# Row scales ahead of evictions, three blocks transposed between the first units, and an exponential moved to the value stage

## The diff under test

The chains of `row_inverse` move: the first ahead of all evictions of unscaled blocks, with ScalarE's root for it ahead of the squares of block 2. Blocks 1 and 2 are transposed unscaled between the units 0 and 1, and block 3 in the middle of unit 1; VectorE evicts all three after `split_lo(1, 1)`. Block 1 goes to the PSUM buffer 2 and block 2 to buffer 3. The scaling of block 2 is shared by ScalarE and GpSimd, and that of block 3 is cut into two halves. The lower bound's exponential on ScalarE and the steps on VectorE that need it move to the beginning of the value stage, with a table set preloaded that holds the logarithm and the exponential.

```diff
+        def x_bank(c):
+            return ps[(0, 2, 3, 2)[c]]
...
         @block.gpsimd
-            for c in range(2):
-                if c == 0:
-                    pool.wait_ge(n1["inv"], 6)
-                pool.tensor_scalar(z_rows[:, c, :], x_rows[:, c, :], first_scale(c + 1), 1.0, ALU.mult, ALU.mult)\
+            for c in range(3):
+                lo = 0 if c < 2 else D // 2
+                if c != 1:
+                    pool.wait_ge(n1["inv"], (6, 0, 12)[c])
+                pool.tensor_scalar(z_rows[:, c, lo:], x_rows[:, c, lo:], first_scale(c + 1), 1.0, ALU.mult, ALU.mult)\
                     .then_inc(n1["rows_pool"], 1)
...
         @block.scalar
             row_squares(1)
+            row_root(0, 3, 0)
             row_squares(2)
-            row_root(0, 3, 0)
             row_squares(3)
             row_root(3, 2, 6)
             split_hi(0, 0)
             act.wait_ge(n1["inv"], 12)
-            act.activation(z_rows[:, 2, :], x_rows[:, 2, :], ACT.Identity, scale=first_scale(3))\
+            act.activation(z_rows[:, 2, 0:D // 2], x_rows[:, 2, 0:D // 2], ACT.Identity, scale=first_scale(3))\
...
             split_hi(1, 1)
             act.wait_ge(const_loaded, 16)
-            act.wait_ge(lb_step, 3)
-            act.activation(lbc[:, 2:4, :], lbc[:, 0:2, :], ACT.Exp).then_inc(lb_step, 1)
...
             n = UNITS["v"]
+            act.preload_act_table_set("natural_log_exp_and_others")
+            act.wait_ge(lb_step, 3)
+            act.activation(lbc[:, 2:4, :], lbc[:, 0:2, :], ACT.Exp).then_inc(lb_step, 1)
             split_hi(n + 2, 0)
...
         @block.vector
+            row_inverse(0, 3, 0, 3)
             copied(0)
-            copied(1)
-            row_inverse(0, 3, 0, 3)
-            copied(2)
             dve.wait_ge(n1["meta_wide"], 1)
...
             row_inverse(3, 2, 6, 5)
             dve.wait_ge(n1["inv"], 12)
-            dve.tensor_scalar(z_rows[:, 3, :], x_rows[:, 3, :], first_scale(4), 1.0, ALU.mult, ALU.mult)\
-               .then_inc(n1["rows_dve"], 1)
+            for lo in (0, D // 2):
+                dve.tensor_scalar(z_rows[:, 3, lo:lo + D // 2], x_rows[:, 3, lo:lo + D // 2], first_scale(4), 1.0,
+                                  ALU.mult, ALU.mult).then_inc(n1["rows_dve"], 1)
             split_lo(0, 0)
...
             split_lo(1, 1)
-            copied(3)
+            for c in range(1, CHUNKS):
+                copied(c)
             dve.wait_ge(const_loaded, 16)
             # three steps of the lower bound stay here; the six behind the exponential move to the value stage
...
         @block.tensor
-            for c in range(3):
-                pe.wait_ge(x_loaded[c], 16)
-                x_turn(c)
+            pe.wait_ge(x_loaded[0], 16)
+            x_turn(0)
             pe.wait_ge(n1["inv"], 6)
             pe.wait_ge(x_copied, 1)
             pe.matmul(ps[0][:, 0, 0:META], first_scale(0, META).to_broadcast([META, P]), ident[0:META, 0:META],
                       start=True, stop=True).then_inc(n1["meta_wide"], 1)
-            pe.wait_ge(x_copied, 3)
...
-            pe.wait_ge(n1["rows_act"], 1)
-            pe.wait_ge(n1["rows_dve"], 1)
             for k in range(6):
+                if k == 0:
+                    pe.wait_ge(n1["rows_act"], 1)
+                elif k == 4:
+                    pe.wait_ge(n1["rows_pool"], 3)
+                if k % 4 == 0:
+                    pe.wait_ge(n1["rows_dve"], 1 + k // 4)
                 z_turn(k, 2)
                 z_turn(k, 3).then_inc(n1["turned"], 1)
...
+            def turn_two():
+                x_turn(1)
+                x_turn(2)
+
+            def turn_last():
+                pe.wait_ge(x_copied, 2)
+                x_turn(3)
-            gemm("qf", T1, HEADS, z_hi, z_lo, KD, first_tile, None, lambda: x_turn(3))
+            gemm("qf", T1, HEADS, z_hi, z_lo, KD, first_tile, None, turn_two, turn_last)
```

More of the change, by code:

```diff
@@ L1202, in copied @@
                 dve.tensor_copy(H[:, :, META + c * P:META + (c + 1) * P],
-                                ps[2 if c == 3 else c][:, :, :].rearrange("p b (k t) -> p (b k) t", k=4))\
+                                x_bank(c)[:, :, :].rearrange("p b (k t) -> p (b k) t", k=4))\
                    .then_inc(x_copied, 1)
@@ L1258, in _ @@
             dve.tensor_tensor(lbc[:, 1, :], lb1, lbc[:, 2, :], ALU.subtract).then_inc(lb_step, 1)
[L1259 to L1270, removed]
             def norm_inverse(s, tokens):
@@ L1338, in _ @@
             n = UNITS["v"]
+            dve.wait_ge(lb_step, 4)
+            dve.tensor_tensor(lbc[:, 0, :], lbc[:, 2, :], lbc[:, 3, :], ALU.add).then_inc(lb_step, 1)
+            dve.wait_ge(lb_step, 5)
+            dve.reciprocal(lbc[:, 1, :], lbc[:, 0, :]).then_inc(lb_step, 1)
+            dve.wait_ge(lb_step, 6)
+            dve.tensor_tensor(lbc[:, 0, :], lbc[:, 2, :], lbc[:, 1, :], ALU.mult).then_inc(lb_step, 1)
+            dve.wait_ge(lb_step, 7)
+            dve.tensor_scalar(lbc[:, 1, :], lbc[:, 0, :], -1.0, 1.0, ALU.mult, ALU.add).then_inc(lb_step, 1)
+            dve.tensor_scalar(lbc[:, 2, :], lbc[:, 0, :], 1.0, -1.0, ALU.mult, ALU.add).then_inc(lb_step, 1)
+            dve.tensor_tensor(lbc[:, 4, :], par[:, pc["final_g"]:pc["final_g"] + KD],
+                              par[:, pc["mix_g"]:pc["mix_g"] + KD], ALU.mult).then_inc(lb_step, 1)
             split_lo(n + 2, 0)
+            dve.wait_ge(lb_step, 10)
             keys(0)
@@ L1961, in x_turn @@
                 for k in range(KD):
-                    x = pe.transpose(ps[2 if c == 3 else c][:, k // 4, k % 4 * P:(k % 4 + 1) * P],
+                    x = pe.transpose(x_bank(c)[:, k // 4, k % 4 * P:(k % 4 + 1) * P],
                                      x_rows[:, c, k * P:(k + 1) * P], ident)
```

## What the kernel has to compute

```
def rmsnorm(x, g):
    y = x * lax.rsqrt(jnp.mean(x * x, axis=-1, keepdims=True) + EPS)
    return y * g

h = jnp.concatenate([meta, x], axis=1)                    # 16 + 512 tokens
lb_all = jnp.cumsum(softmax(lb_logits, axis=0), axis=0)   # the lower bound of the forget gate
z = rmsnorm(h, norm1_g)
proj = z @ w_in                                           # q, f, i, og, pin, ga, gb
f = lb + (1 - lb) * sigmoid(f_logit)                      # in hgrn2_mixer
h = h + mix @ w_out                                       # the unscaled h is needed again here
```

## Where the time went without the edit

| | |
|---|---|
| median of 3 runs | 2104.51 us (2104.12 to 2259.88) |
| the profiled execution | 2103.05 us, span 2101.2 us |
| TensorE busy | 2068.2 us, 98% |
| VectorE busy | 1066.3 us, 51% |
| ScalarE busy | 845.7 us, 40% |
| ScalarE's table load for the lower bound's exponential; the exponential; the load behind it | 1.28; 0.22; 1.28 us |
| one block of eight transposes at the full clock (weight loads) | 0.90 us |
| low part of one weight unit on VectorE (`split_lo`) | 1.22 us |
| VectorE's product with the sigmoid, which frees unit 0's buffer | 0.71 us |
| ScalarE idle before its first weight unit of the value stage | 5.36 us |
| VectorE idle before its first weight unit of the value stage | 5.25 us |
| TensorE's waits in the first 200 us: meta tokens' load; before unit 2; row scales; block load; GpSimd's scaled rows; ScalarE's scaled rows; first z_lo | 3.8; 2.6; 1.5; 1.2; 0.9; 0.8; 0.6 us |

### One profiled run, no edit

One profiled execution on the slowest core, in us unless ns is written; L12 is line 12 of the kernel. 1 busy time (PEld: TensorE's weight loads), 2 busy tenths in 40 slices (PEclk: granted clock), 3 DMA queues, 4 the chain that ended last, 5 costly groups with the idle time before them and its releaser, 6 DMA issues.

```text
span 2101.2 us, 32292 instructions
## 1 busy us (share of the span) xinstructions
PE 2068.2 (98%) x11899; PEld 1798.9 (86%) x11899; DVE 1066.3 (51%) x1788; ACT 845.7 (40%) x1323; POOL 189.4 (9%) x176
## 2 busy tenths in 40 slices
PE   7999999999999999999999999999999999999998
PEld 7999999999988888888888888888888888888887
DVE  4224777555652666546654433444435654433443
ACT  5534444543222544445733222334435643322333
POOL 0003000110110000101000000110104001100100
PEclk9999999999999999999999999999999999999999
DMA  4322111123333333331023332333322033333332
GB/s 129 104 85 80 41 41 41 55 87 92 96 98 109 90 90 107 94 110 51 1 61 99 91 105 85 99 105 96 90 81 73 3 90 90 102 99 87 93 99 81
DMA packets 321919, 174.98 MB, mean 83 GB/s; under 512 B 6560, under 2 KB 319136, under 8 KB 321840
## 3 DMA queue, kind: packets, MB, share of 16 engines
q1 hardware_dynamic: 321840, 173.92, 28.4%
HBM read 171.80 MB, written 2.10 MB: 83 GB/s over the span
## 4 chain that ended last, share of the span: by engine, by line
PE 68%; DVE 1%; issue 1%; ACT 0%; POOL 0%; POOLq 0%; DVEq 0%; ACTq 0%
PE ps L1901 38%; PE ps L1907 19%; PE ps L2396 3%; PE ps L2420 3%; PE ps L2376 2%; PE ps L2405 2%; PE ps L2346 0%; PE ps L2454 0%; PE ps L2017 0%; ACT w_hi L711 0%; PE ps L2259 0%; DVE w_lo L1192 0%; PE ps L2007 0%; PE ps L2312 0%; PE ps L2333 0%
## 5 line engine op out<-in xcount | busy, mean ns | idle before, releaser
L1192 DVE TENSOR_TENSOR w_lo<-raw,w_hi 128x1024 fp32r<-128x1024 f32 (+2 forms) x298 | 383.9, 1289 | 520.1 <-ACT w_hi L711 518.8
L1901 PE MATMUL ps<-z_hi,w_hi 128*128 128x512 f32 (+2 forms) x2128 | 643.5, 343 | 4.1 <-ACT w_hi L711 2.6
L1901 PE MATMUL ps<-z_lo,w_hi 128*128 128x512 f32 (+2 forms) x2128 | 634.5, 338 | 0.0
L711 ACT ACTIVATE w_hi<-raw 128x1024 fp32r<-128x1024 f32 (+2 forms) x298 | 328.4, 1102 | 465.5 <-PE ps L1907 417.1
L1907 PE MATMUL ps<-z_hi,w_lo 128*128 128x512 f32 (+2 forms) x2128 | 443.8, 339 | 0.0
L1901 PEld LDWEIGHTS ps<-z_hi,w_hi 128*128 128x128 f32 x2128 | 366.3, 188 | 56.0 <-issue 4.5
L1901 PEld LDWEIGHTS ps<-z_lo,w_hi 128*128 128x128 f32 x2128 | 365.1, 188 | 44.8
L1907 PEld LDWEIGHTS ps<-z_hi,w_lo 128*128 128x128 f32 x2128 | 344.2, 188 | 45.2
L1901 PE MATMUL ps<-g_hi,w_hi 128*128 128x512 f32 (+1 forms) x539 | 209.4, 390 | 0.5 <-POOL g_lo L643 0.5
L1901 PE MATMUL ps<-g_lo,w_hi 128*128 128x512 f32 (+1 forms) x539 | 208.8, 389 | 0.0
L643 POOL TENSOR_TENSOR g_lo<-gv,g_hi 128x512 f32 x66 | 85.7, 1298 | 1082.6 <-ACT g_hi L1048 1082.6
(11 more groups left out here) (311 smaller groups left out, 2334.2 us busy)
## 6 DMA issues: line engine op xcount, KB each, us to landing
raw<-w_gate_up SPq DMA_DIRECT2D x88, 512.0 KB, 3.7
raw<-w_down SPq DMA_DIRECT2D x48, 704.0 KB, 4.3
raw<-w_in SPq DMA_DIRECT2D x44, 512.0 KB, 3.7
raw<-w_up SPq DMA_DIRECT2D x44, 512.0 KB, 3.7
raw<-w_out SPq DMA_DIRECT2D x24, 512.0 KB, 3.7
raw<-w_in_b SPq DMA_DIRECT2D x14, 512.0 KB, 3.6
raw<-w_in_a SPq DMA_DIRECT2D x12, 512.0 KB, 3.6
raw<-w_branch SPq DMA_DIRECT2D x8, 512.0 KB, 3.7
```

Of the source, the lines that this page charges most:

```text
L711: act.activation(w_hi[s][:, 0:width], raw[s][:, 0:width], ACT.Copy).then_inc(hi_done, 1)
L1192: dve.tensor_tensor(w_lo[s][:, 0:width], raw[s][:, 0:width], w_hi[s][:, 0:width].bitcast(F32), ALU.subtract).then_inc(lo_done, 1)
L1901: pe.matmul(out, w_hi[s][:, w0 + k * P:w0 + (k + 1) * P], rhs[:, lo:lo + width], start=a, stop=False)
```

## Timing with the edit

Change in run time: -0.20%.

| | median | against before |
|---|---|---|
| before | 2103.6 us (20 runs) | |
| the change | 2098.8 us (20 runs) | ratio 0.9980, 95% interval 0.9973 to 0.9987 |
| profiled execution | 2098.21 us, span 2096.4 us | span 4.8 us less than 2101.2 us |

The kernel became faster by 0.2%, some 4.2 us by the ratio (2.7 to 5.7 us). The forecast started from the median of three executions, 2104.51 us; over twenty it is 2103.6 us, so 0.9 us of the distance was in the starting point. Two executions far above all others (2259.88 and 4072.37 us), both of the kernel before, are left out of the ratio.

What follows compares the result with a forecast made beforehand. TensorE was busy for 98% of the span, so only its idle time at the two touched places could move the end. Minus 2.5 us at the start, 0 in the first units and 0 in the value stage gave 2102.0 us, range 2099.8 to 2105.0.

Steps and rivals of the forecast that it cites:

- The first product 2.5 us earlier through the chains: Kernel start: earlier row-scale chains and split scaling let the first product begin at about 16.9 instead of 19.37 us.
- Nothing gained or lost from the first unit to the third: First units: added transposes and the exponential's leaving balance, 9.56 us to the third unit against 9.5 before; 0 us.
- the low clock of the kernel before was taken to cost nothing: Kernel start: clock noted at 0.50 from 14 to 16 us before the change, with no term for it in the sum.
- strongest way to the other side: Start: longer thin stretch brings low clock into first unit, second wait grows; 3.5 us given back, 2105.5 us; no own chance.
- The moved exponential free in the value stage: Value stage: ScalarE and VectorE have 5 us of idle time for the moved steps; 0 us.

Runs made afterwards that it cites:

- the four of its variants: Changed kernel with the bound's exponential put back (2106.31 us), third unit delayed by spare VectorE products (2104.29 us), or two or four spare transpose blocks (2100.97, 2102.05 us).
- the second: The changed kernel, unaltered, measured again against the kernel before on another chip: 2099.13 us, ratio 0.9983 (0.9974 to 0.9992).

## Looking back

### Why the prediction was wrong

The main cause of the measured gain is that the lower bound's exponential, with two table loads of 1.28 us each and a wait for VectorE in front of it, left ScalarE's queue ahead of the third weight unit. Moved alone, in the kernel before, it gave 3.1 of the 3.5 us that the whole change gave on the same chip. It had made TensorE wait 2.64 us for the PSUM buffer of the first unit, and in two of four profiles the granted clock fell behind that wait.

The measured median, 2098.8 us, lies 3.2 us below the forecast of 2102.0. Of these, 0.9 us are the starting point: the forecast subtracted 2.5 us from the median of three executions, 2104.51 us, and twenty have 2103.6. Another 1.7 us are the gain itself, 4.2 us by the ratio. The other 0.6 us are the difference between the ratio and the medians.

**The first product 2.5 us earlier through the chains: right in kind, 2.06 us measured.** Counted from the first block's transposes it went from 13.41 to 11.35 us; the span shows 2.71 us because the block landed 0.65 us earlier in that execution.

**Nothing gained or lost from the first unit to the third: nearly right.** The forecast had 9.56 us from the first unit's end to the third unit's beginning, against 9.54 before; it was 9.28. But the sum hid how its parts are tied. The forecast set the exponential's leaving against the transposes that were added, called it nothing together, and so booked the gain to the chains. With the chains moved and the exponential put back the kernel took 3.65 us more than before; with the exponential moved and the chains left, 3.1 us less. The two extra blocks of transposes (1.76 us) and the later evictions more than eat what the chains bring (the third unit began 32.33 us after the first transpose, before 29.74) unless the exponential is gone, and moving the exponential alone already removes the whole wait.

**Together 2.3 us by the third unit against a forecast of 2.5 us.** In the first pair of profiles it began 27.42 us after the first transpose, against 29.74. That this comes so near is in part luck: the chains brought 0.44 us less than forecast and the stretch behind the first unit 0.26 us more.

**The step that failed: the low clock of the kernel before was taken to cost nothing.** The forecast summed from one execution in which the clock was back at 1.00 before the first product and stayed there behind the 2.64 us wait. Three more profiles of the same kernel show this to be the lucky case: once the 0.50 reached to 22.2 us and made the third unit 1.64 us late, twice the clock fell behind the wait and the third unit took 1.5 us longer. Over the four profiles that unit ends 37.05 us after the first transpose (35.88, 37.39, 37.53 and 37.41), with the change at 33.56 and 33.54: 3.5 us, not 2.3, so this term was worth 1.2 us. The four profiles are like the other executions in this: their mean granted clock is 0.9955, that of 33 executions of the same kernel 0.9954. Neither of the changed kernel's two profiles, nor any of the four of its variants, has the low clock before 30 us, and behind a wait of 0.64 us it fell in none of four. The forecast's strongest way to the other side had it the wrong way round: it held that the thin stretch from 8 to 11 us might bring the clock down and cost 3.5 us, and the clock stayed at 1.00 through 3.2 us without a matmul.

The Trainium skill's "TensorE: Matmul & The Clock Gate" ("What's actually happening") says that a gate sets TensorE's clock by how busy the engine has been recently, and lists two states, half and full. The profiles agree: the granted clock was 0.50 or 1.00 (a value between, such as 0.72, is the mean of a window with both), and the same pair of matmuls took 0.64 us at the one and 0.41 us at the other. The Trainium skill's same page ("Why this matters for your kernels") also advises to leave no long idle gaps between bursts of matmuls. That fits the 5.59 us and 3.75 us waits, after which the clock fell in the one profile of each. It doesn't fit the start, where 3.2 us without a matmul left the clock at 1.00 in six profiles and shorter pauses brought it down in five, nor the wait of 2.64 us, behind which it fell in two of four; here the measurements decide.

**The moved exponential free in the value stage: right.** No wait of TensorE was added there. The logarithm of that stage now needs no table load of its own either: in the kernel before, one of 1.28 us stood in front of it, and in the changed kernel it follows the rounding at once, without a load. The Trainium skill, "ScalarE: Activation LUTs" ("Table sets: the hidden batching unit"), states that one set holds both functions. The trace agrees: one load at 116.38 us serves the exponential at 117.67 and the logarithm at 122.69.

What stays open is the second attention layer. It took 120.9 to 121.0 us in three of four profiles of the kernel before and 119.6 us in both of the changed kernel. All profiles have a wait of TensorE of 2.21 us that ends near 1588 us; behind it the same piece of ten matmuls took 4.5 us in the slower ones, with the granted clock down to 0.50, and 2.95 us in the others. Layers that began at 1551.74 and 1552.02 us had no such dip of the clock and one at 1551.81 had it, so how late the layer begins doesn't decide it. Between the means of the four profiles before and the two after, the end moved by 4.0 us: the start accounts for 3.5 us, the two layers together for 1.2 us, and the rest of the program gives 0.7 us back. Whether the change has a hand in the 1.2 us is not shown. The intervals are also wide: 2.7 to 5.7 us in the first comparison and 1.7 to 5.5 us in the second.

### What to carry to other kernels

A chain that is moved ahead pays only as far as the next queue lets it: list what stands in front of the buffer that the third tile needs before counting the first tile's gain, here a 16-column exponential with two table loads, and a wait for another engine, between two weight units. Idle time of TensorE can have a price beyond its length, which varied here from execution to execution of one kernel, so that a sum from one profile was off by 1.5 us in one such place; look at the granted clock in more than one execution where the forecast is of that size. The two halves of this change brought 3.1 us less and 3.65 us more when each was done alone, and 3.5 us less together: they are no terms to be added up.

### What was not expected of the hardware

- The clock stayed at 1.00 through 3.2 us without any matmul, in all six profiles that have the changed kernel's start. In the kernel before, the start has two shorter pauses of TensorE, of 1.5 to 1.8 and 0.9 us, with 0.4 us of work between them; the clock fell to 0.50 within the second pause in all five profiles that have this start.
- One and the same wait of 2.64 us before the third unit was followed by a fall of the clock in two of four profiles (the unit took 7.7 us instead of 6.1 us). Waits of 3.75 and 5.59 us were each followed by one in their single profile.
- When the low clock at the start of the kernel before ended differed from execution to execution, from 16.0 us to 22.2 us.
